# A two-layer mixed model step: prompt attention between the chunks of the first projection, and both ends of the kernel by tiles

## The edit

1. **Start.** Norm 0 becomes a `Norm` like the others, with its squares made in two halves; h comes tile by tile, with `in_hi` for the two first chunks around it. The high parts of all 13 chunks are made by ScalarE, the low parts of all by VectorE.
2. **Projection.** `in_e_tensor` is written out by hand. The columns are reordered (`IN_FIRST`): queries, keys and values of head pairs 0 and 1, then of 2 and 3, then the recurrence's. Chunk 0 does its high passes for each tile as it comes, then the low weights. The load order `IN_ORDER` has two modulation units' chunks (units 2 and 3) between the projection's, after chunks 2 to 5 and 8 to 11.
3. **Prompt attention between the chunks.** Step n = 0 to 7 is head pair n // 2, query block n % 2. Chunk c has the scores of step c - 2 inside it, the transposes of step c - 4 before those, and the values of step c - 4 at its end. The scores use 32 rows of projT as they are, without masked copies; the first query block uses 128 keys. The scale moves into the exponential and the slopes.
4. **Token shift** on VectorE, by chunks, in the last three chunks and after them. GpSimd has no part in it.
5. **First keys** are loaded after the load of chunk 8, without a wait for the token shift; the key buffers lie elsewhere in memory.
6. **Modulation units.** Unit 4 stands behind the projection, 5, 6 and 7 in the preparation of the recurrence, 8, then 9 and 10, then 11 behind the three tiles.
7. **End.** The second scatter uses the banks 0 to 3 and waits for nothing. Residual, squares, sums, gain and store go by tiles.

```diff
-    def norm_scale(dve, k):
...
-        nc.vector.tensor_tensor(hT[:, :, :], xT[:, :, :],
-                                rstd[:, :].unsqueeze(1).to_broadcast([P, KT, T]), ALU.mult)
+    def in_hi(act, c):
+        in_landed(act, ("in", c))
+        if c >= 2:
+            in_done(act, ("in", c - 2))
+        act_copy(in_parts(c)[0], in_weights(c)).then_inc(hi_ready, 1)
+    MOD_ENDS = {2: (0, 0), 3: (0, 1), 4: (0, 2), 5: (0, 3), 8: (1, 0), 9: (1, 1), 10: (1, 2), 11: (1, 3)}
+    MOD_TURNS = {6: 2, 12: 3}
+    def in_e_tensor(pe):
...
+        for c in range(1, N_IN_E):
+            n = c - 2
+            pe.wait_ge(lo_ready, c + (S_IN_E + 1))
+            if c >= 2:
+                pe.wait_ge(proj_copied, c - 1)
+            w = in_parts(c)
+            for q in range(KT):
+                if q == 2 and c in MOD_TURNS:
+                    mod_turn(pe, MOD_TURNS[c], 6)
...
+                if q == 4:
+                    if c == 3:
+                        value_turn(pe, 0, 7)
+                    if 0 <= n - 2 < 8:
+                        pattn_turn(pe, n - 2)
+                    if 0 <= n < 8:
+                        pattn_scores(pe, n, 0)
+                if q == 5 and 0 <= n < 8:
+                    pattn_scores(pe, n, 1)
+                for t in range(2):
+                    mm = three_passes(...)
+            mm.then_inc(chunk_done, 1)
+            if 0 <= n - 2 < 8:
+                pattn_values(pe, n - 2)
+            if c in MOD_ENDS:
+                mod_chunk(pe, *MOD_ENDS[c])
...
+    def in_e_scalar(act):
+        for c in range(1, N_IN_E + 1):
+            n = c - 2
+            in_e_copy(act, c - 1)
+            if c == 1:
+                lambda_scalar(act)
+            if c in MOD_TURNS:
+                in_done(act, ("mod", MOD_TURNS[c] - 2, 3))
+                mod_row(act, MOD_TURNS[c], 6)
+            if 0 <= n - 3 < 8:
+                pattn_out(act, n - 3)
+            if 2 <= c + 1 < N_IN_E:
+                in_hi(act, c + 1)
+            if 0 <= n - 1 < 8:
+                pattn_exp(act, n - 1)
...
+            if 0 <= n - 2 < 8:
+                pattn_turned(act, n - 2)
+    def in_e_vector(dve):
+        in_lo(dve, 0)
+        in_lo(dve, 1)
+        lambda_vector(dve)
+        for c in range(1, N_IN_E):
+            n = c - 2
+            if 0 <= n - 2 < 8:
+                pattn_weights(dve, n - 2)
+            if c + 1 < N_IN_E:
+                in_lo(dve, c + 1)
+            if c in MOD_TURNS:
+                mod_vector(dve, MOD_TURNS[c], 6)
...
+            if 0 <= n < 8:
+                pattn_max(dve, n)
+            for x in {10: (6, 7), 11: (8, 9), 12: (10, 11)}.get(c, ()):
+                shift_vector(dve, x)
...
+    def pattn_scores(pe, n, m):
+        j, b = n // 2, n % 2
+        keys = P * (b + 1)
...
+        for h2 in range(2):
+            r = slice(64 * h2 + 32 * m, 64 * h2 + 32 * m + 32)
+            mm = nc.tensor.matmul(ps[:, 4 + h2, m * keys:m * keys + keys], projT[r, j, b * P:b * P + P],
+                                  projT[r, j + 4, 0:keys], start=True, stop=True)
+        mm.then_inc(pa_scored if m else pa_halved, 1)
...
-        mod_tensor(pe, G_MOD1, 6, 8)
+        mod_tensor(pe, G_MOD1, 4, 6)
+        mod_tensor(pe, G_MOD1, 5, 7)
...
-    MOD_AFTER = (7, 8, 9)
+    MOD_AFTER = ((6,), (7, 8), (9,))
...
-        pe.wait_ge(last_acc, 1)
-        scatter_tensor(1, last_pe)
+        scatter_tensor(1, last_pe, 0)
...
+        for item in IN_ORDER:
+            g = G_IN[item]
...
+            sp.wait_ge(chunk_done, g + 1)
+            sp.dma_start(ring[:, g % RING, 0:KT * 2 * P], src).then_inc(landed[g % RING], 16)
+            if item == ("in", 8):
+                first_keys(sp)
...
+        for m in range(0, KT, 2):
+            sp.wait_ge(y_tile, m + 2)
+            sp.dma_start(o["y"][:, m:m + 2, :], hT[:, m:m + 2, :]).then_inc(stores, 16)
...
-        split_lo_all(pool, G_IN_E, S_IN_E, 2, KT, 2 * P)
-        shift_pool(pool)
```

676 lines of the change are left out of this document (339 added, 337 removed).

## The computation

```python
hn = rmsnorm(x, norm1_g) * (1 + sc1) + sh1
proj = hn @ w_in_e                   # 3328 columns: q, k, v (512 each), then 1792 for the recurrence
s = einsum(q, k) * scale - slope * dist   # two maps a head, causal; samples: 1024 cached keys in pages of 128
pr = softmax(s)[:, 0] - lam * softmax(s)[:, 1]
oa = rmsnorm(pr @ v) * (1 - lam_init)
xb = pb + (prev - pb) * mu_b         # token shift of the recurrence's columns
... recurrence over xb ...
x = x + g1 * (concat(oa, ob) @ w_out_e)
x = x + g2 * swiglu(...)
```

## Where the time went without the edit

| | us |
|---|---|
| median of 3 runs | 1644.05 |
| lowest, highest | 1642.78, 1644.84 |
| the profiled execution | 1639.58 |
| its span, first to last instruction | 1637.7 |

### Profiler output for the unedited kernel

How to read it: one execution, slowest core, us unless ns; L and a number is a source line. 1 busy time by engine, 2 the same in 40 slices (tenths; PEclk the granted TensorE clock), 3 DMA queues, 4 the chain that set the end, 5 groups by cost and what they waited for, 6 DMA issues and landing times.

```text
span 1637.7 us, 27625 instructions
## 1 busy us (share of the span) xinstructions
PE 1427.1 (87%) x10821; PEld 1280.5 (78%) x10821; DVE 1016.0 (62%) x1311; ACT 641.8 (39%) x717; POOL 169.1 (10%) x120
## 2 busy tenths in 40 slices
PE   3697568976889968999997999996999999999993
PEld 2697344435888846999997998993999999999992
DVE  2554753436656645454455557575787888778884
ACT  2111232232131212434322224333577677767761
POOL 1202102310000001000064103051000000000000
PEclk9798778978898678999998999997999999999996
DMA  8344668955022032334533533342678888888880
GB/s 348 125 143 145 257 256 285 389 205 206 15 90 104 3 132 103 127 140 144 192 142 103 189 129 114 119 175 115 246 289 311 297 327 294 311 319 297 306 306 40
DMA packets 48566, 321.07 MB, mean 196 GB/s; under 512 B 6032, under 2 KB 6176, under 8 KB 19376
## 3 DMA queue, kind: packets, MB, share of 16 engines
q1 hardware_dynamic: 41328, 292.53, 48.4%
q0 software_dynamic: 7168, 27.54, 4.7%
HBM read 315.66 MB, written 4.39 MB: 195 GB/s over the span
## 4 chain that ended last, share of the span: by engine, by line
PE 66%; issue 12%; DVE 11%; ACT 4%; DMA 2%; DVEq 2%; POOL 1%; ACTq 0%; SPq 0%; POOLq 0%
PE ps L327 33%; PE ps L2341 4%; PE ps L2343 4%; PE ps L2342 4%; PE ps L1511 3%; PE ps L2292 2%; PE ps L465 2%; PE ps L347 1%; ACT wexp L316 1%; PE ps L765 1%; DVE arena L1330 1%; PE ps L956 1%; PE ps L393 1%; DVE hT L2474 1%; PE ps L1517 1%
## 5 line engine op out<-in xcount | busy, mean ns | idle before, releaser
L2261 DVE TENSOR_TENSOR wexp<-ring,wexp 128x2816 fp32r<-128x2816 f32 x98 | 302.9, 3091 | 65.5 <-ACT wexp L316 65.3
L327 PE MATMUL ps<-hx_hi,wsplit 128*128 128x320 f32 x1120 | 252.1, 314 | 22.6 <-DVE hx_lo L444 18.1
L316 ACT ACTIVATE wexp<-ring 128x2816 fp32r<-128x2816 f32 x98 | 250.8, 2559 | 27.3 <-PE ps L2343 27.2
L327 PEld LDWEIGHTS ps<-hx_hi,wsplit 128*128 128x128 f32 x1120 | 192.0, 192 | 23.3 <-issue 23.3
L327 PE MATMUL ps<-hx_lo,wsplit 128*128 128x320 f32 x560 | 175.7, 314 | 0.0
L2341 PE MATMUL ps<-wexp,xg_hi 128*128 128x352 f32 x512 | 168.5, 329 | 2.7 <-DVE xg_lo L2479 2.7
L2343 PE MATMUL ps<-wexp,xg_lo 128*128 128x352 f32 x512 | 165.4, 323 | 0.0
L2342 PE MATMUL ps<-wexp,xg_hi 128*128 128x352 f32 x512 | 165.1, 322 | 0.0
L306 DVE TENSOR_TENSOR wsplit<-ring,wsplit 128x2048 fp32r<-128x2048 f32 (+1 forms) x49 | 115.2, 2352 | 30.9 <-ACT wsplit L316 30.3
L306 POOL TENSOR_TENSOR wsplit<-ring,wsplit 128x2048 fp32r<-128x2048 f32 (+1 forms) x18 | 94.6, 5256 | 375.1 <-ACT wsplit L316 375.1
L316 ACT ACTIVATE wsplit<-ring 128x2048 fp32r<-128x2048 f32 (+1 forms) x49 | 98.9, 2017 | 77.6 <-PE ps L327 67.2
(11 more groups left out here) (392 smaller groups left out, 2650.4 us busy)
## 6 DMA issues: line engine op xcount, KB each, us to landing
ring<-in_exp_w SPq DMA_DIRECT2D x100, 1408.0 KB, 7.2
ring<-in_w_mod SPq DMA_DIRECT2D x48, 1024.0 KB, 8.0
ring<-in_ffn_gu SPq DMA_DIRECT2D x22, 1024.0 KB, 4.7
arena<-in_cache_v POOLq DMA_DIRECT2D x64, 256.0 KB, 5.6
arena<-in_cache_k SPq DMA_DIRECT2D x64, 256.0 KB, 5.8
ring<-in_w_in_o SPq DMA_DIRECT2D x16, 1024.0 KB, 4.8
ring<-in_w_in_e SPq DMA_DIRECT2D x13, 1024.0 KB, 4.8
ring<-in_ffn_down SPq DMA_DIRECT2D x8, 1408.0 KB, 6.2
```

The source lines that it names most:

```text
L316: return nc.scalar.activation(out, in_, ACT.Copy)
L327: mm = nc.tensor.matmul(out, u, v, start=first and p == 0, stop=last and p == 2)
L2261: eng.tensor_tensor(lo, ring[:, expert_slot(j), :], hi.bitcast(F32), ALU.subtract).then_inc(lo_exp, 1)
```

## A guess before measuring

TensorE bound the projection, no engine the prompt attention, TensorE and DMA the decode attention. Terms -10.9, -60.4, +1, +11, +10.2 and -13.5 sum to -62.6: 1639.6 to 1577.0 us profiled, 1581 against the median; range 1563 to 1601.

## Timing with the edit

Run time went down by 3.2%.

The changed kernel took 1589.72 us, the median of 4 runs (1587.97 to 1596.01), against 1643.45 for the kernel before (4 runs beside them, 1642.78 to 1644.84): a ratio of 0.968, 95% interval 0.965 to 0.971. The forecast was 1581 us, with a range of 1563 to 1601. The profiled execution took 1587.97 us, its span 1586.0 against 1637.7 before. I cut both spans at the same points of the work.

The account below looks back on a forecast made before the run.

Parts of the forecast that it names:

- Start: Kernel start to chunk 1: weights land as before, h reaches TensorE by tiles, chunk 1 starts at 52.5 us; -10.9 us.
- Chunks with the attention inside: Chunks 1 to 12: projection 84.5 us plus scores, transposes, values, modulation, shape changes and waits on TensorE; 121.3 us.
- The 58 changes at 0.17 us: Inside the chunks: about 58 changes of array shape, each idling TensorE's weight side 0.17 us; 9.9 us, ends 0 and 19.
- The end of that stretch: Behind the last chunk: unit 4's last weights land, then matmuls, copy, transposes and contention with keys and values; 8 us.
- decode attention: Decode attention stage: the first batch's values now load late, but the engines have slack; +1 us, ends 0 and 6.
- Preparation: Preparation of the recurrence: third unit directly behind the second waits for ring loads; +11 us, ends 5 and 13.
- unit pair: Second recurrence tile: unit 10 behind unit 9 waits for ring loads lasting until 520.4 us; +10.2 us, ends 5 and 12.
- Tail: Kernel end: second scatter no longer waits, residual, norm and store go by tiles; -13.5 us, ends -10 and -16.
- The rule on changes of mode: Interleaved chunks: changing tiling mode drains TensorE, so the 9.9 us stand; without it the term is 0, time 1571 us.
- Late waits in the chunks: Rival 1: modulation loads beside the projection's delay landings, up to 2.5 us late in six chunks; +15 us, 1596; chance 0.24.
- The displaced units: Rival 2: the two units moved to preparation and second recurrence tile are hidden; -21 us, 1560; chance 0.12.
- The ring as the bound of the chunks: Rival 3: loads freed one chunk later put chunks in series, 19.6 us each; slower, 1695 us; chance 0.04.

Follow-up runs that it names:

- run 11: Changed kernel with the first and last norms' square-sum products against 64 equal columns instead of one: 10.47 and 9.98 us per 24 products, against 10.37 and 10.40.
- Runs 1 to 3: Changed kernel with VectorE pre-adding first-norm squares (1583.6 us); with unit 0 before the 24 products (1583.46 us); with both plus VectorE adds in the last norm (1581.76 us).
- run 5: Changed kernel with each of a head pair's four score products standing alone, 16 more places: chunks 1 to 12 took 128.9 us against 116.0.
- run 10: Changed kernel unedited, measured again: 1593.96 us, ratio 0.9703.
- run 4: Changed kernel with loads of modulation units 5 to 11 cut to an eighth of their columns: preparation 38.7 us for 44.6, unit pair 12.4 for 19.8.
- run 6: Changed kernel with both maps' score products together at k tile 4, one place per chunk instead of two: chunks 1 to 12 took 115.8 us, 0.3 less.
- run 3: Changed kernel with VectorE pre-adding first-norm squares, unit 0 ahead of the sum, and VectorE adding tiles 4 to 7 in the last norm: 1581.76 us, ratio 0.9613.
- run 8: Changed kernel with one modulation unit behind each tile, unit 11 in the stage behind the recurrence, unit 5's rows written earlier: 1564.6 us, ratio 0.9525.
- run 7: Changed kernel with the prompt's attention between the chunks left out: chunks 1 to 12 took 99.6 us, against 116.2.

## Review

### Why the prediction was right, and where it missed

The time lay in the range, 8.7 us above the point. Part of this closeness is luck: by the first table the stages that came out slower than forecast add up to 21 us and those that came out faster to 10. By its steps:

- **Start, -10.9 forecast, -2.6 measured.** The failed step is "the modulation weights still land as before, so the shift and scale rows are still written at 37.6 us". They were written at 46.0, 8.5 us later. The row behind it was right, but the sum left out what the new first norm puts in front of unit 0 on TensorE: its 24 products were priced nowhere in the start, and in the tail only as "sums against one column in place of 6.92 us". They take 10.4, at half clock. Unit 0 starts 5.7 us later than before (25.90 for 20.19), and its own products take 2.0 us more, since the clock had risen under the old sums and did not under the new ones (run 11); the last 0.7 lie behind unit 0. Its ring slots come free late, and the loads stop meanwhile (the DMA share is 0.00 from 23.12 to 25.90). Runs 1 to 3 show it: -4.5 with 3 products, -10.3 with unit 0 ahead as well. The step behind it, tiles, low halves and chunk 0 in 14.9 us, took 14.8.
- **Chunks with the attention inside, 121.3 forecast, 116.2 measured.** The projection's 84.5 held: chunk 1, with nothing inside it, took the same 7.04 us as before. The scores in pairs side by side were the right choice over one after another: two shared a place in the time of one (run 5). The 58 changes at 0.17 us were priced at 9.9; at the 0.21 of run 5 they are 12.2. So the 5.1 us that came out better are in waits (2 in place of 4), in turns and values, whose records overlap each other, and in modulation, 1.19 us a chunk with its change, so 6.2 for eight without, against 7.4 (a chunk's 16 records stand in 1.09 us between two projection matmuls, and the next comes 0.10 late).
- **The end of that stretch, 8 forecast, 6.9 measured; decode attention, +1 and -2.4.** The first was right in kind. Of the second neither the sign nor the size is shown, since both are smaller than this stage's own spread (run 10).
- **Preparation, +11 and +10.6; unit pair, +10.2 and +13.3.** The mechanism, four ring slots whose loads are set off by the unit in front, was right, and run 4 splits it: 5.9 and 7.4 us go with the landing. The term of the pair was mis-sized by 3. The forecast had unit 10's loads complete 9.2 us behind unit 9 (511.25 to 520.4); its last chunk came 11.4 us behind it (451.6 to 463.0), and took TensorE 1.93 us where a chunk at full clock takes 1.07. In between the third chunk came 3.95 us after the second (456.57 to 460.52) in place of 2.5. A load for unit 11 had been issued at 455.6, when unit 10's first chunk had been used; that it shared the DMA engines with the third and fourth fits, but no run tried it.
- **The next tile, 0 and +2.8.** No term held it. The tile's first group, 64 records, took 6.70 us at a granted clock of 0.55, against 3.84 at 1.00 before: this is the whole +2.8.
- **Tail, -13.5 and -10.1.** The term that failed is again the sums: 10.40 us from the first product to the last, 5.3 of them behind the last square. They ran at half clock; at the spacing of the same products in norms 1 to 3 the 24 would take about 5.4 us (an estimate: 48 records at the 0.112 us of run 11). The scatter was at half clock in this profile too, and at full clock in run 10's, whose tail took 24.0: of the 3.4 us up to 1.5 change from execution to execution.
- **The rule on changes of mode.** A place costs TensorE 0.42 us beside its columns in run 5, so the 9.9 us that the forecast kept were rather too few. By the Trainium skill, TensorEngine Tiling (Array Packing), Key Properties, a change of tiling mode drains TensorE: run 5 agrees that a change costs, though it doesn't show what TensorE does meanwhile. A wait for one's own result (run 6, 0.39 us by the difference) is about as long as the change there and back.
- **The rivals.** Late waits in the chunks (+15) didn't come, but run 3 shows their chain: 2.4 us in one chunk once the start is faster. The displaced units weren't hidden; run 8 shows that unit 11 could be, after which units 9 and 10 no longer stand in a pair. The ring as the bound of the chunks (slower) didn't come: the chain showed only with the attention left out, and cost 4.0 us then (run 7).

### What to carry to other kernels

When work moves into another stage, price also what now stands first in an engine's order, however small it looks: a product with one column is not cheap if its 128 weight columns are new each time (0.43 us at half clock), and whatever stands ahead of the instruction that frees a buffer delays every load behind it. Put a step that needs its own loads where its engine is idle and alone, not behind another of its kind: of two in a row the second pays the landing, and the one in the idle stretch cost nothing. A place with another array shape between full-size products cost 0.42 us beside its columns, so products that can run side by side are best put into one place. Before crediting an edit with a faster group of products, look at the granted clock in a second profile of the unedited kernel: here it alone moved the tail by 1.5 us.
